# Query, key and dense-FFN projections made as rows of tokens, then turned by TensorE transposes, in a two-layer hybrid encoder

**Profiler page.** One profiled execution on the slowest core, in us unless ns is written; L12 is line 12 of the kernel. 1 busy time (PEld: TensorE's weight loads), 2 busy tenths in 40 slices (PEclk: granted clock), 3 DMA queues, 4 the chain that ended last, 5 costly groups with the idle time before them and its releaser, 6 DMA issues.

```text
span 1674.8 us, 27561 instructions
## 1 busy us (share of the span) xinstructions
PE 1660.7 (99%) x10038; PEld 1471.3 (88%) x10038; DVE 1418.1 (85%) x1662; ACT 1204.0 (72%) x1503; POOL 110.5 (7%) x113
## 2 busy tenths in 40 slices
PE   9999999999999999999999999999999999999997
PEld 9989999999998999988888888888888888888875
DVE  7898876556678996799999999999999999899997
ACT  5587665434557875488888888888888888888875
POOL 0231000000002100040000000000000000000052
PEclk9999999999999999999999999999999999999999
DMA  8659455555545444489999999999999999999994
GB/s 294 200 167 391 169 172 170 188 195 162 195 155 154 137 156 164 152 343 406 378 385 385 372 397 383 353 406 378 352 411 378 365 400 372 381 387 369 381 400 190
DMA packets 163427, 493.72 MB, mean 295 GB/s; under 512 B 8608, under 2 KB 13008, under 8 KB 163344
## 3 DMA queue, kind: packets, MB, share of 16 engines
q1 hardware_dynamic: 156656, 471.28, 76.0%
q0 software_dynamic: 6576, 21.23, 4.0%
q10 hardware_dynamic: 112, 0.08, 0.0%
HBM read 475.23 MB, written 17.32 MB: 294 GB/s over the span
## 4 chain that ended last, share of the span: by engine, by line
PE 96%; DVE 3%; ACT 1%; issue 0%; ACTq 0%; DVEq 0%
PE bank L1459 30%; PE bank L1461 29%; PE bank L1460 29%; DVE wlo L949 2%; PE bank L1777 1%; PE bank L1613 1%; PE bank L1644 1%; PE bank L1629 1%; PE bank L1582 1%; PE bank L1726 1%; PE bank L1574 0%; PE bank L1599 0%; ACT whi L788 0%; PE bank L1765 0%; PE bank L1566 0%
## 5 line engine op out<-in xcount | busy, mean ns | idle before, releaser
L949 DVE TENSOR_TENSOR wlo<-raw,whi 128x1024 fp32r<-128x1024 f32 x878 | 1054.2, 1233 | 192.9 <-ACT whi L628 111.7
L788 ACT ACTIVATE whi<-raw 128x1024 fp32r<-128x1024 f32 x672 | 706.7, 1062 | 156.9 <-PE bank L1461 152.4
L1459 PE MATMUL bank<-whi,act 128*128 128x512 f32 x1344 | 528.3, 393 | 3.9 <-DVE wlo L949 3.9
L1461 PE MATMUL bank<-whi,act 128*128 128x512 f32 x1344 | 524.2, 390 | 0.0
L1460 PE MATMUL bank<-wlo,act 128*128 128x512 f32 x1344 | 523.7, 390 | 0.0
L1459 PEld LDWEIGHTS bank<-whi,act 128*128 128x128 f32 x1344 | 252.5, 188 | 57.5 <-DVE wlo L949 6.7
L1461 PEld LDWEIGHTS bank<-whi,act 128*128 128x128 f32 x1344 | 252.4, 188 | 53.0
L1460 PEld LDWEIGHTS bank<-wlo,act 128*128 128x128 f32 x1344 | 252.6, 188 | 50.9
L628 ACT ACTIVATE whi<-raw 128x1024 fp32r<-128x1024 f32 x206 | 213.0, 1055 | 94.7 <-PE bank L1461 92.7
L1459 PE MATMUL bank<-hhi,whi 128*128 128x256 f32 x896 | 258.5, 289 | 0.0
L1460 PE MATMUL bank<-hlo,whi 128*128 128x256 f32 x896 | 254.2, 284 | 0.0
(11 more groups left out here) (217 smaller groups left out, 1111.2 us busy)
## 6 DMA issues: line engine op xcount, KB each, us to landing
raw<-in_moe_w SPq DMA_DIRECT2D x336, 1024.0 KB, 8.3
raw<-in_w_in SPq DMA_DIRECT2D x50, 1024.0 KB, 5.3
raw<-in_ffn_w SPq DMA_DIRECT2D x33, 1024.0 KB, 5.1
slot_rows<-zero POOLq DMA_DIRECT2D x9, 1024.0 KB, 18.5
raw<-in_w_o SPq DMA_DIRECT2D x8, 1024.0 KB, 5.1
raw<-in_wb_w_out SPq DMA_DIRECT2D x4, 1024.0 KB, 5.1
raw<-in_na_w_out SPq DMA_DIRECT2D x4, 1024.0 KB, 5.8
raw<-in_conv_w_out SPq DMA_DIRECT2D x4, 1024.0 KB, 5.0
```

Of the source, the lines that this page charges most:

```text
L788: sc.activation(whi[:, s * PIECE:(s + 1) * PIECE], raw[:, r:r + PIECE], ACT.Copy).then_inc(hi_ready, 1)
L949: dv.tensor_tensor(wlo[:, w], raw[:, r:r + PIECE], whi[:, w].bitcast(F32), ALU.subtract).then_inc(lo_ready, 1)
L1459: pe.matmul(out, ahi, bhi, start=first, stop=False, skip_group_check=True)
L1461: return pe.matmul(out, alo, bhi, start=False, stop=last, skip_group_check=True)
```

**Old kernel.**

| what | measured |
|---|---|
| median of three runs | 1675.95 us |
| the profiled execution | 1676.83 us, its span 1674.8 us |
| TensorE busy | 1660.7 us, 99% |
| VectorE busy | 1418.1 us, 85% |
| ScalarE busy | 1204.0 us, 72% |
| GpSimd busy | 110.5 us, 7% |
| chain of waits, by engine | PE 96%, DVE 3%, ACT 1% |
| VectorE busy, 45 to 110 us | 56.9 of 65 us |
| VectorE busy, 210 to 450 us (dense FFN) | 149.8 of 240 us |
| granted clock, 65 to 70 us and mean | 0.66; 0.998 |
| TensorE's idle time in the last expert, put down to wlo | 3.9 us in 6 waits |
| mean of one VectorE reduce of 128x1024 (`stat<-big`); of one split (`wlo`) | 1.22 us; 1.23 us |
| start: warm-up matmuls of TensorE; first wlo | 2.88 to 12.35 us; 10.38 us |

**Task.**

```python
def rmsnorm(x, g):
    return x * lax.rsqrt(jnp.mean(x * x, axis=-1, keepdims=True) + EPS) * g
...
for layer in range(DEPTH):
    h = rmsnorm(x, attn_norm_g[layer])
    z = h @ w_in[layer]            # 1024 x 7424: conv a|g, B q|k|v, C q|k|v, gates
    za, zbq, zbk, zbv, zc, zg = jnp.split(z, SPLITS, axis=-1)
    y_a = conv_mixer(za, ...)      # GLU, depthwise conv of 31 taps, LayerNorm, silu, projection
    ob = window_attention(q=zbq, k=zbk, v=zbv, ...)     # 8 heads of 64, 2 key/value heads;
    oc = neighbourhood_attention(cq, ck, cv, ...)       # q and k go through rmsnorm per head
    y_b, y_c = ob @ wb_w_out[layer], oc @ na_w_out[layer]
    x = x + (g_A * y_a + g_B * y_b + g_C * y_c) @ w_o[layer]
    hf = rmsnorm(x, ffn_norm_g[layer])
    if layer % 2 == 0:
        x = x + (silu(hf @ ffn_w1) * (hf @ ffn_w3)) @ ffn_w2        # 1024 -> 2816 -> 1024
    else:
        x = x + moe_swiglu(hf, ...)                                  # 1024 -> 3584 -> 1024, per expert
```

**Patch.** q, k of both attentions and the dense FFN's w1 and w3 blocks are computed with the tokens as the stationary operand and 512 columns of weights streamed (256 for `bkv`, k and v together). Sums of squares become a VectorE reduce along the row, k is normed there, and `turn_rows` turns q and k back to channels x tokens by transposes, which ScalarE copies out of PSUM. The FFN's product is made as rows, turned (`turn_product`) and then split. `sum_heads`, the spreads of B's and C's k and of the FFN's norm, and eight `warm` matmuls a layer are gone. The last expert's gated sum moves from GpSimd to VectorE as one operation for each gather. The first chunk is loaded in two halves, and the warm-up at the start has 21 matmuls instead of 30.

```diff
-    return (first + blk("bkv") + do("half0", "bq") + do("sums", "bks") + do("roots", "bks") + do("half1", "bq")
-            + do("spread", "bks") + do("evac", "bq") + do("norm", "bks") + blk("cq", *do("sums", "bqs"), *do("roots", "bqs"), *attend(0),
-                                                                       *do("scale", 0))
-            + do("warm", 8) + nxt(0) + blk("ck", *do("sums", "cqs"), *do("roots", "cqs"), *apply(0))
-            + nxt(1) + blk("cv", *do("sums", "cks"), *do("roots", "cks"), *apply(1))
-            + do("spread", "cks") + do("norm", "cks") + nxt(2) + blk("gB0", *apply(2)) + nxt(3) + blk("gB1", *apply(3))
+    def rows(name, *more):
+
+        return do("reduce", name) + do("roots", name) + [x for kind in more for x in do(kind, name)]
+
+    return (first + blk("bkv") + do("half0", "bq") + rows("bks", "knorm") + do("quart2", "bq") + do("qturn", "bkv")
+            + do("quart3", "bq") + do("evac", "bq")
+            + do("quart0", "cq") + do("qturn", "bq") + rows("bqs") + do("quart1", "cq") + attend(0) + do("quart2", "cq")
+            + do("scale", 0) + do("quart3", "cq") + do("evac", "cq")
+            + do("quart0", "ck") + nxt(0) + do("quart1", "ck") + do("qturn", "cq") + rows("cqs") + apply(0) + do("quart2", "ck")
+            + do("quart3", "ck") + do("evac", "ck")
+            + nxt(1) + do("half0", "cv") + rows("cks", "knorm") + apply(1) + do("quart2", "cv") + do("qturn", "ck")
+            + do("quart3", "cv") + do("evac", "cv") + nxt(2) + blk("gB0", *apply(2)) + nxt(3) + blk("gB1", *apply(3))
...
-FFN_STEPS = ([(f"quart{i}", (0, "f1_0")) for i in range(2)] + [("sumsq0", (0, "rms2")), ("roots", (0, "rms2"))]
-             + [("quart2", (0, "f1_0")), ("spread", (0, "rms2")), ("quart3", (0, "f1_0")), ("rb", (0, "rms2")),
-                ("evac", (0, "f1_0"))] + [x for b in ffn_blocks()[1:] for x in block_steps(b[0])])
+def ffn_steps():
+
+    w = [("quart0", "f1_0"), ("quart1", "f1_0"), ("sumsq0", "rms2"), ("roots", "rms2"), ("quart2", "f1_0"), ("quart3", "f1_0"),
+         ("evac", "f1_0")]
+    for (_, n), *_ in ffn_blocks()[1:]:
+        turn = 0 if n == "f1_1" else int(n[3:]) + 1 if n[:2] == "f2" and int(n[3:]) + 1 < len(FFJ) else None
+        w += [("half0", n)] + ([("fturn", turn)] if turn is not None else []) + [("half1", n), ("evac", n)]
+    return [(kind, (0, n)) for kind, n in w]
+
+
+FFN_STEPS = ffn_steps()
...
+                    if c == 0:
+                        sp.dma_start(slot_view(0, rows)[:, 0:rows // 2], weight_view(src, l, k, rows // 2, c0, ncol)).then_inc(first_loaded, 16)
+                        sp.dma_start(slot_view(0, rows)[:, rows // 2:rows],
+                                     weight_view(src, l, k + rows // 2, rows // 2, c0, ncol)).then_inc(raw_loaded[0], 16)
+                    else:
+                        load_chunk(c, slot_view(c, rows), weight_view(src, l, k, rows, c0, ncol),
+                                   2 * (c - NRAW) + 2 if c >= NRAW else None)
...
-                    v = gates[:, (c % 2) * D:(c % 2 + 1) * D]
-                    own(pool.tensor_scalar(y_got[c], y_got[c], stat[:, 44 + c:45 + c], None, ALU.mult))
-                    own(pool.tensor_tensor(v, v, y_got[c], ALU.add))
-                pool.sem_inc(combined, 1)
-
-            pool.wait_ge(gate_ready, 1)
-            combine(0)
+                                            in_offset=bass.IndirectOffsetOnAxis(ap=y_row[b][:, c:c + 1], axis=0)).then_inc(y_loaded[c], 16)
+
+            load_y(0)
             pool.wait_ge(flag_ready, 1)
             most = pool.value_load(stat[0:1, 95:96].bitcast(I32), min_val=0, max_val=S)
...
+                if key in reduced.order:
+                    reduced.wait(sc, key)
+                    n = HD if name in ("bks", "cks") else 1
+                    sqrt_done.fire(sc.activation(stat[:, o:o + w], stat[:, o:o + w], ACT.Sqrt, scale=1.0 / n, bias=eps64 if n == 1 else eps), key)
+                    return
...
-                    f_scaled.wait(sc, j)
-                    act_evac.fire(sc.activation(gates[:, 0:w], gates[:, 0:w], ACT.Silu), key)
+                    w = FFJ[j] * P
+                    block_done(sc, key)
+                    if j:
+                        dve_evac.wait(sc, (0, f"f3_{j - 1}"))
+                    else:
+                        root.wait(sc, (0, "rms2"))
+                    for t, b in enumerate(banks(key)):
+                        ins = sc.activation(gates[:, t * 512:t * 512 + w], b[:, 0:w], ACT.Silu, scale=rms_row[:, t:t + 1])
+                    act_evac.fire(ins, key)
...
-                    aux_done.wait(sc, (l, {"bq": "bks'0", "cq": "bqs", "ck": "cqs"}[name]))
+                    reduced.wait(sc, (l, {"bq": "bks", "cq": "bqs", "ck": "cqs"}[name]))
                     for i, b in enumerate((b0, b1)):
                         sc.activation(qk[:, base + i * 512:base + (i + 1) * 512], b[:], ACT.Copy)
+                    for i, b in enumerate((b0, b1)):
                         ins = sc.activation(sq[:, i * 512:(i + 1) * 512], b[:], ACT.Square)
                     act_evac.fire(ins, key)
...
-                    sc.activation(tile(qk, Q["bk"]), b0[:, 0:S], ACT.Copy)
-                    sc.activation(sq[:, 0:S], b0[:, 0:S], ACT.Square)
-                    act_evac.fire(sc.activation(vB[:, :], b1[:, 0:S], ACT.Copy), key)
+                    base = Q["bk"] * S
+                    for t, b in enumerate((b0, b1)):
+                        sc.activation(sq[:, t * P:(t + 1) * P], b[:, 0:P], ACT.Square)
+                        sc.activation(qk[:, base + t * P:base + (t + 1) * P], b[:, 0:P], ACT.Copy)
...
+            def turned_product(j):
+
+                f_turned.wait(sc, j)
+                if j >= 2:
+                    block_done(sc, (0, f"f2_{j - 2}"))
+                for i in range(FFJ[j] // 2):
+                    ins = sc.activation(ffn_hi(j)[:, i * 512:(i + 1) * 512], bank[i][:], ACT.Copy)
+                g_hi.fire(ins, j)
+
+            def turned_rows_out(key):
+
+                l, name = key
+                base, n = rows_of(name)
+                q_turned.wait(sc, key)
+                for i, b in enumerate(banks(key)[:(n + 1) // 2]):
+                    w = min(n - 2 * i, 2) * S
+                    dst = qk[:, base + i * 512:base + i * 512 + w]
+                    if name in ("bkv", "ck"):
+                        c = 80 + 2 * l + (name == "ck")
+                        ins = sc.activation(dst, b[:, 0:w], ACT.Copy, scale=stat[:, c:c + 1])
+                    else:
+                        ins = sc.activation(dst, b[:, 0:w], ACT.Copy)
+                q_ready.fire(ins, key)
...
-                    for i in range(0, w, 512):
-                        ins = dv.tensor_tensor(gates[:, PIECE + i:PIECE + i + 512], gates[:, i:i + 512],
-                                               (b0, b1)[i // 512][:], ALU.mult)
+                    w = FFJ[j] * P
+                    act_evac.wait(dv, (0, f"f1_{j}"))
+                    if j:
+                        f_turned.wait(dv, j - 1)
+                    for t, b in enumerate((b0, b1)):
+                        ins = dv.scalar_tensor_tensor(gates[:, PIECE + t * 512:PIECE + t * 512 + w], b[:, 0:w], rms_row[:, t:t + 1],
+                                                      gates[:, t * 512:t * 512 + w], ALU.mult, ALU.mult)
...
-            def k_norm(l, name, first, n):
-
-                aux_done.wait(dv, (l, name))
-                v = qk[:, first * S:(first + n) * S]
-                g = gain[:, 2 * l + (name[0] == "c"):2 * l + (name[0] == "c") + 1]
-                normed.fire(dv.scalar_tensor_tensor(v, v, g, auxbank((l, name))[:, 0:n * S], ALU.mult, ALU.mult), (l, name))
+
+            def turned_product(j):
+
+                g_hi.wait(dv, j)
+                for i in range(FFJ[j] // 2):
+                    w = slice(i * 512, (i + 1) * 512)
+                    ins = lo_of(ffn_lo(j)[:, w], bank[i][:], ffn_hi(j)[:, w])
+                g_lo.fire(ins, j)
+
+            def row_sum(key):
+
+                l, name = key
+                o, w = ROWS[name]
+                act_evac.wait(dv, (l, ROWS_OF[name]))
+                reduced.fire(dv.tensor_reduce(stat[:, o:o + w], sq[:, 0:w * HD].rearrange("p (n f) -> p n f", f=HD), AX.X, ALU.add), key)
+
+            def k_norm(key):
+
+                l, name = key
+                o, w = ROWS[name]
+                base, n = rows_of(name)
+                root.wait(dv, key)
+                v = qk[:, base:base + n * S].rearrange("p (n f) -> p n f", f=HD)
+                knormed.fire(dv.tensor_tensor(v, v, stat[:, o:o + w].unsqueeze(2).broadcast_to([P, w, HD]), ALU.mult), key)
+
+            def swap_halves(l):
+
+                q_ready.wait(dv, (l, "bkv"))
+                dv.tensor_copy(tile(qk, Q["swap"])[0:64], tile(qk, Q["bk"])[64:128])
+                swapped.fire(dv.tensor_copy(tile(qk, Q["swap"])[64:128], tile(qk, Q["bk"])[0:64]), l)
...
+            def combine(b, c):
+
```

(112 more changed lines are left out.)

59 lines of the change are left out of this document (25 added, 34 removed).

**Effect.** Run time stayed within half a per cent, up by 0.16%.

The kernel after takes 1678.86 us (median of 20 runs, 1677.23 to 1680.91) against 1676.03 us before (20 runs): ratio 1.0016, 95% interval [1.0009, 1.0023]. It is slower by 0.17%, where 1658 us was forecast with a range of 1649 to 1668 us; the measured time lies outside it.

The account below looks back on a forecast made before the run. The prediction took TensorE, 99% busy, as the bound. Gains of 12.4 (sums, transposes), 3 (wider form), 4 (`bkv`), 2 (clock), 1 (start) and 2 us (last expert) made 24; less 3 us a layer, it forecast 1658 us, range 1649 to 1668.

Parts of the forecast that it names:

- the sums and transposes: In each layer, removed sums, spreads and warm matmuls 9.7 us, added transposes and refill gaps 3.5 us: 12.4 us off for two.
- the wider form: Wide matmuls, 0.23 us against two narrow at 0.12: 3 us saved in the layers; the FFN's 5 us taken back by transposes.
- `bkv`: In the block making k and v together, 48 matmuls instead of 72 save 2 us a layer, 4 us.
- what leaves TensorE's queue counts directly: TensorE, 99% busy and 96% of the chain of waits, bounds the stretch, so removed work counts if VectorE keeps up.
- gave back only 3 us a layer: VectorE gets some 2.6 us more a layer and becomes nearly the limit; queries and keys arrive later: 3 us a layer lost.
- strongest way to the other side: TensorE waits at turns and splits behind full VectorE, clock drops, over 24 us given back: 1682 us; slower had chance 0.04.
- the 24 us sum: Whole kernel: all expected gains together, 24 us, before 3 us a layer is given back.
- eight warm matmuls: In each layer, leaving them out removes 1.78 us from TensorE's queue, counted in full as gain.
- a low clock that would vanish: In layer 0, thin sums are followed by a granted clock of 0.66 for 5 us; without it 2 us return, perhaps.
- The dense FFN: Wide matmuls save 5 us over 528 pairs in the FFN, which its 44 transposes take back.
- The start: The changed start of the kernel gives 1 us.
- The last expert: With the sum on VectorE instead of GpSimd, 2 of the 3.9 us of waits come back.

**Why the prediction was wrong.**

**What held.** The prices of TensorE's own work were right. Wide matmuls start 0.23 us apart as forecast, eight transposes take 0.79 to 0.97 us, and the head sums, spreads and warm matmuls left the queue. In layer 0, from the first split of `bkv` to the first of the block gC0 (117.4 us before, 120.4 us after), TensorE's waits are 10.7 us after, and the three drops of the clock cost 5.0 us (0.28 x 6, 0.34 x 5 and 0.27 x 6); before it is 0 and 1.7 us (0.34 x 5). The work itself went from 115.7 to 104.7 us, 11.0 us less; the prediction's terms for the sums and transposes, the wider form and `bkv` come to 9.7 us a layer.

**The step that failed: "what leaves TensorE's queue counts directly".** The prediction read TensorE at 99% busy, with hardly a wait, as proof that its own work set the pace, and gave back only 3 us a layer. The main cause of the outcome is that TensorE came to wait for the chains through VectorE and ScalarE: 21.6 us in eight waits ahead of turns, against 0.5 us before. Its work had been cover for these chains, and the change made the cover shorter and the chains longer at once. In layer 0 the waits and the lower clock took back 14.0 us where 3 were allowed (10.7 us of waits, and 5.0 us of clock against 1.7 before). With the q and k part alone undone (its projections, sums, norms, order and warm matmuls as before), the waits are gone and the kernel takes 1669.93 us, 8.9 us less than with it.

The prediction did name this as its strongest way to the other side (waits at the turns and the splits behind a full VectorE, with clock drops in the gaps), at a chance of 0.04 for slower and 1682 us. The waits at the turns and the clock drops came; at the splits TensorE waited only 0.3 us, and VectorE was busy 85% of the stretch in layer 0. The figure did not fit its own words: 1682 us needs 30 us of the 24 us sum given back, and not "over 24".

That the cover was already thin could be read in the trace before. The eight warm matmuls stood just ahead of the turn of the first probabilities, and in layer 1 the turn waited 0.5 us even so (scores, then turn, before):

```profile
504.15 1.56 PE L1613 MATMUL bank<-qk 64*128 64x256 f32 x8
...
513.95 1.09 PE L1629 MATMUL bank<-con,big 128*128 128x128 f32 x8 [0.51 <-ACT big L762]
```

Taken away alone, from the kernel with the q and k part undone, they gave nothing (1671.29 against 1669.93 us) and left 4.5 us of waits. The prediction counted them as 3.6 us gained.

**The chains also got longer, by their place in the queues.** The prediction named reduce, root, transpose and copy, but priced only VectorE's extra busy time, 2.6 us a layer. That price was nearly right: from the first split of `bkv` to the first of the block gC0 in layer 0 VectorE is busy 99.65 us before and 102.76 us after, 85% of the stretch both times. (Between 45 and 110 us before, the trace has it busy 55.7 us, not 56.9.) What the price left out was what stood ahead of what. The scores of the first pair of heads ended at 62.29 us; VectorE, after:

```profile
60.47 1.21 DVE L1196 TENSOR_REDUCE stat<-sq 128x16 f32<-128x1024 f32 x1
62.06 0.25 DVE L1321 RECIPROCAL stat<-stat 128x16 f32<-128x16 f32 x1 [0.38 <-ACT stat L682]
63.01 1.23 DVE L1018 TENSOR_TENSOR wlo<-raw,whi 128x1024 fp32r<-128x1024 f32 x1 [0.70 <-ACT whi L661]
64.15 1.27 DVE L1089 SCALAR_TENSOR_TENSOR conv<-vpad,par,conv 128x256 f32<-128x256 f32 x3
65.34 0.87 DVE L1236 SCALAR_TENSOR_TENSOR big<-bank,stat,bias 128x256 f32<-128x256 f32 x2
```

The scores wait 3.0 us behind a split that itself waited for ScalarE's `whi`, held up by the root, and behind three taps. Before, VectorE was idle when the scores came:

```profile
65.78 0.24 DVE L1238 RECIPROCAL stat<-stat 128x16 f32<-128x16 f32 x1
66.78 1.70 DVE L1155 SCALAR_TENSOR_TENSOR big<-bank,stat,bias 128x256 f32<-128x256 f32 x4 [0.75 <-PE bank L1613]
```

From the start of the scores to the turn took 9.8 us before in layer 1, where it waited for the chain, and 12.7 us after in both layers. So nearly all of the first long wait, 3.2 us, is the longer chain; TensorE had 9.5 us of work in between in layer 0, against 10.7 before. The second wait, ahead of the second turn, is in ScalarE's queue, after:

```profile
85.66 1.06 ACT L806 ACTIVATE qk<-bank 128x512 f32<-128x512 f32 x2
86.73 1.28 ACT L682 ACT_TABLE_LOAD   x1
88.70 0.31 ACT L682 ACTIVATE stat<-stat,con 128x16 f32<-128x16 f32 x1 [0.69 <-DVE stat L1196]
88.92 1.69 ACT L827 ACTIVATE big<-big,stat 128x256 f32<-128x256 f32 x4
```

The scaling of the probabilities (L827), whose denominators were ready at 86.16 us, stands behind the copy of the turned q, a table load and a root that waits for the reduce. With the reduce and root of C's q moved behind the use of the first probabilities (and k's moved ahead), the scaling started at 86.71 us instead of 88.92, and the wait fell from 2.5 to 1.1 us. The third wait, ahead of the turn of C's k, is in VectorE's: k's squares were ready at 94.70 us, their reduce came at 105.34 us, and VectorE had hardly a gap between.

```profile
102.65 0.85 DVE L1089 SCALAR_TENSOR_TENSOR conv<-vpad,par,conv 128x256 f32<-128x256 f32 x2
103.42 1.22 DVE L1018 TENSOR_TENSOR wlo<-raw,whi 128x1024 fp32r<-128x1024 f32 x1
104.55 0.87 DVE L1089 SCALAR_TENSOR_TENSOR conv<-vpad,par,conv 128x256 f32<-128x256 f32 x2
105.34 1.21 DVE L1196 TENSOR_REDUCE stat<-sq 128x16 f32<-128x1024 f32 x1
106.93 0.25 DVE L1321 RECIPROCAL stat<-stat 128x16 f32<-128x16 f32 x1 [0.37 <-ACT stat L682]
107.21 1.22 DVE L1205 TENSOR_TENSOR qk<-qk,stat 128x1024 f32<-128x1024 f32 x1
```

This is the dearest of the waits: 4.4 us and a low clock behind it, between the second and the third turn, where 5.0 us are lost in layer 0 and 6.6 us in layer 1. Nothing needs the turned k before the scores of the fifth pair of heads, which start at 129.29 us, 20.8 us after the turn at 108.49 us. TensorE waited for it at this point because it stands there in TensorE's fixed order; a later place for it was not tried.

The Trainium skill, in "TensorE: Matmul & The Clock Gate", section "Architectural detail: the array is 16× 32×32, not 1× 128×128", says that ScalarE and VectorE are strict FIFO, while TensorE only pulls weight loads ahead; these rows agree, since a ready operation starts up to 10.6 us late.

Two experiments show that place and load are both behind the waits. Moving only the reduces, roots and norm of C's q and k in every engine's order, with no instruction changed, gave 1667.83 us, 11.0 us less, and 15.9 us of such waits, with `apply`, the use of the turned probabilities, now among the waiting. Cutting 37 taps of the convolution a layer to one column, so that part of it was left out, gave 1664.16 us, 14.7 us less, and 10.9 us of waits. Both together gave 1658.05 us with 10.0 us left. A remainder of 5 us a layer is not accounted for one by one: it sits ahead of the first two turns of probabilities, 0.6 us ahead of the turn of B's k, and ahead of an `apply` that waits for VectorE to take up the scores; no run took it away.

**The clock.** The prediction expected to gain 2 us by a low clock that would vanish. The low clock behind the thin sums did vanish (65 to 70 us: 0.66 before, 1.00 after), but low clock came back after the waits: the mean granted clock fell from 0.998 to 0.992, some 10 us of the span (0.006 x 1677). With idle matmuls in the waits the clock stayed at 1.00 and the kernel took 1674.97 us, 3.9 us less than after. Only that much was on the path, since slow work between two chain-bound turns merely shortens the second wait.

Not every wait was followed by a low clock: with only the row steps moved, TensorE waited 3.16 us ahead of the first turn of layer 0, and the granted clock from 73.8 to 75.7 us was 1.00.

The Trainium skill, same page, section "What's actually happening", says that an idle TensorE drops from 2.4 to 1.2 GHz and comes back once busy; the windows behind the waits (0.72, 0.66, 0.73) and the run with the waits filled (1.00) agree. The 0.66 before, behind the thin sums, followed no wait of TensorE.

**The other terms.** The dense FFN gained 1.6 us where 0 was forecast. The start gained 0.2 us and not 1: the first split came 1.3 us earlier, but TensorE then waited 1.1 us for the folded squares. The last expert gained 4.4 us where 2 were forecast. Its waits for splits fell from 3.9 to at most 0.3 us, and GpSimd hardly works beside the splits any more: in 75 us TensorE is busy 75.00 us against 71.32, and GpSimd 6.55 against 35.81. That the one is the cause of the other is read from the two traces; no run isolated it. The four combined operations cost VectorE 1.28 us each.

**What to carry to other kernels.**

An engine at 99% with no waits is not proof that its work sets the end: look how long each chain through the other engines takes from its release to its use, and how much work covers it. Where the two are within a microsecond or two, work taken from between them is lost, and filler matmuls placed there are a sign of it. When operations move to an engine with an in-order queue, price where each stands beside the chains' operations, not only the busy time that they add.

**What the runs showed of the hardware.**

- A fp32r matmul of 256 columns costs 0.120 us and one of 512 columns 0.226 to 0.232 us from start to start, so a wide one saves only 0.01 us against two narrow ones. In `bkv` before, two thirds of whose matmuls stream 128 columns, the mean was 0.109 us, which would make those about 0.103 us: hardly cheaper than 256 columns (an estimate, (3 x 0.109 - 0.120) / 2).
- Eight fp32 transposes of 128 x 128 took 0.79 to 0.97 us from their start to that of the next matmul, and 1.90 us behind a wait of 3.17 us, where the granted clock was 0.50.
- A split of 128 x 1024 on VectorE took 1.21 to 1.23 us alone. The three that took 6.40 us with GpSimd at work on SBUF beside them were not slowed alike: they took 1.90, 1.21 and 3.43 us, the last beginning while GpSimd's `tensor_tensor` of the same size ran. Just before, five splits of 1.21 us each ran within one GpSimd `tensor_scalar` that took 8.98 us instead of 2.85 to 3.39 (GpSimd's times are rough). In these rows one engine held the other up, rather than both running slower. The Trainium skill, "GPSIMD Engine Reference", section "1. Specifications", says that GpSimd shares its SBUF interfaces with VectorE and contends with VectorE instructions of two SBUF inputs; the split has two such inputs, and the trace agrees.
- A tap cut from 256 columns to one still took 0.16 us instead of 0.42 us (three in 0.47 us against 1.27 us), so making operations small takes away less than their width suggests.
